# State-space stage reordered: the recurrence begins behind the first input slot, the other slots in halves between its products

**Profiler page.** One profiled execution on the slowest core, in us unless ns is written; L12 is line 12 of the kernel. 1 busy time (PEld: TensorE's weight loads), 2 busy tenths in 40 slices (PEclk: granted clock), 3 DMA queues, 4 the chain that ended last, 5 costly groups with the idle time before them and its releaser, 6 DMA issues.

```text
span 1419.7 us, 28084 instructions
## 1 busy us (share of the span) xinstructions
PE 1344.8 (95%) x11076; PEld 1296.2 (91%) x11076; DVE 693.5 (49%) x1179; ACT 680.5 (48%) x937; POOL 1026.3 (72%) x797
## 2 busy tenths in 40 slices
PE   6889999999999779999999959999999999999999
PEld 5778999999999659999999946999999998999999
DVE  7896565555463775655555585311113354311112
ACT  7424544444655676444446445544435444634442
POOL 1134988888778707888887672888887765788885
PEclk9899999999999789999999977999999999999999
DMA  6401555545447403455554530554554433355440
GB/s 251 178 2 60 202 181 183 185 177 178 148 152 224 176 1 127 178 181 184 188 187 137 193 119 1 178 179 178 182 188 170 149 119 119 123 197 185 177 148 30
DMA packets 33879, 217.07 MB, mean 153 GB/s; under 512 B 3684, under 2 KB 7429, under 8 KB 8197
## 3 DMA queue, kind: packets, MB, share of 16 engines
q1 hardware_dynamic: 29808, 209.05, 41.2%
q10 hardware_dynamic: 3988, 6.85, 1.9%
HBM read 213.26 MB, written 2.62 MB: 152 GB/s over the span
## 4 chain that ended last, share of the span: by engine, by line
PE 60%; POOL 20%; issue 10%; DVE 8%; ACT 2%; DMA 1%; DVEq 0%; POOLq 0%; SPq 0%; ACTq 0%
POOL w_lo L338 19%; PE up L1310 14%; PE up L1311 13%; PE up L1312 13%; PE acc L1310 4%; PE acc L1311 4%; PE acc L1312 4%; PE up L1414 2%; PE side L1317 2%; DVE s_work L901 1%; DVE mix L1196 1%; PE side L1488 1%; DVE mix L1093 1%; DMA ring<-in_stream 1%; DVE mix L1078 1%
## 5 line engine op out<-in xcount | busy, mean ns | idle before, releaser
L338 POOL TENSOR_TENSOR w_lo<-ring,w_hi 128x512 fp32r<-128x512 f32 x764 | 989.1, 1328 | 289.8 <-ACT w_hi L400 288.6
L1310 PE MATMUL up<-opnd,w_hi 128*128 128x256 f32 x2208 | 637.7, 289 | 7.0 <-DVE mix L770 1.7
L1311 PE MATMUL up<-opnd,w_lo 128*128 128x256 f32 x2208 | 625.1, 283 | 0.0
L1312 PE MATMUL up<-opnd,w_hi 128*128 128x256 f32 x2208 | 625.1, 283 | 0.0
L400 ACT ACTIVATE w_hi<-ring 128x2048 fp32r<-128x2048 f32 x193 | 368.2, 1909 | 275.4 <-PE up L1312 215.1
L1310 PEld LDWEIGHTS up<-opnd,w_hi 128*128 128x128 f32 x2208 | 423.8, 192 | 13.4 <-issue 4.4
L1311 PEld LDWEIGHTS up<-opnd,w_lo 128*128 128x128 f32 x2208 | 423.9, 192 | 1.4
L1312 PEld LDWEIGHTS up<-opnd,w_hi 128*128 128x128 f32 x2208 | 423.8, 192 | 0.0
L1310 PE MATMUL acc<-opnd,w_hi 128*128 128x256 f32 x736 | 208.5, 283 | 2.5 <-DVE opnd L992 2.5
L1311 PE MATMUL acc<-opnd,w_lo 128*128 128x256 f32 x736 | 208.3, 283 | 0.0
L1312 PE MATMUL acc<-opnd,w_hi 128*128 128x256 f32 x736 | 208.3, 283 | 0.0
...
## 6 DMA issues: line engine op xcount, KB each, us to landing
ring<-in_stream SPq DMA_DIRECT2D x197, 1024.0 KB, 4.8
...
mix<-in_s_c ACTq DMA_DIRECT2D x1, 1024.0 KB, 14.2
...
```

The source lines that it names most:

```text
L338: ins = nc.gpsimd.tensor_tensor(w_lo[:, b, cols], ring[:, r, cols], w_hi[:, b, cols].bitcast(f32), ALU.subtract)
L1310: MM(o, l_hi, r_hi, start=start, stop=False, skip_group_check=True)
L1311: MM(o, l_lo, r_hi, start=False, stop=False, skip_group_check=True)
L1312: return MM(o, l_hi, r_lo, start=False, stop=stop, skip_group_check=True)
```

**Starting point.**

| | us |
|---|---|
| median of three runs | 1420.57 (1420.54 to 1421.25) |
| the profiled execution | 1421.47, span of its core 1419.7 |
| TensorE busy in the span | 1344.8 (95%) |
| VectorE / ScalarE / GpSimd busy | 693.5 / 680.5 / 1026.3 |
| first scan of the recurrence | starts at 61.55 |
| last `s5_low`, behind which slot 4 ends | ends at 128.70 |

**Computes.**

```python
u = h @ w_in                                   # h = rms_norm(x)
ab = exp((lr + i*li) * dt)                     # one complex number per group and state
bb = f(ab) * b                                 # 64 groups, 64 states, 16 inputs each
# per chunk of 128 tokens: x[t] = ab * x[t-1] + bb @ u[t]
y = real(c @ x) + d_skip * u
g = gelu(y); val, gate = split(g @ w_glu)
x = x + val * sigmoid(gate)
```

**Change tried.**

- SP asks for B and C itself, directly behind slot 0 and ahead of slots 1 to 4. It no longer waits for `s5_cm` before the ring goes on.
- TensorE transposes B first, then does slot 0, then the sum of squares as eight matmuls (`sq_sum` on VectorE goes). Slots 1, 2 and 3 are done in halves of four k, between the recurrence's products.
- VectorE does `turns` for part 0 alone. For parts 1 to 3 ScalarE multiplies (eight 128x128 instructions, `s5_turns`) and rounds (one 128x1024), and VectorE subtracts in one instruction (`less_whole`). The sign of the sine is turned to fit.
- ScalarE no longer packs C: `complex_product` reads it unpacked, in four 64x1024 instructions in place of two 128x1024.
- `evacuate` 1, 2, 3, `less_whole` 2, 3 and `w_low(slot 4)` lie inside the recurrence loop. `s5_output` and `s5_low` come one a turn rather than two every second turn; `s5_output` always reads `side`.
- `s_bn`, `s_t1` and `ssm_x` move into buffers of `w_hi` and `w_lo` (tensor `s5_work`), so ring buffer 0 is free earlier, and the high and low part of slot 4 must wait for C and for slot 3.

```diff
-        s_craw, s_cn = halves(flat(s_cs)[:, 2048:4096]), halves(flat(s_sn)[:, 2048:3072], GDIM)
-        s_t0, s_t1 = halves(flat(s_sn)[:, 3072:4096], GDIM), halves(ring[:, 0, 0:1024], GDIM)
-        s_bt, s_bn = halves(ring[:, 5]), halves(ring[:, 0, 1024:2048], GDIM)
+        s_craw = halves(flat(s_cs)[:, 2048:4096])
+        s_t0, s_t1 = halves(flat(s_sn)[:, 3072:4096], GDIM), halves(s5_work[:, 0, 1, 0:1024], GDIM)
+        s_bt, s_bn = halves(ring[:, 5]), halves(s5_work[:, 0, 1, 1024:2048], GDIM)
+        ssm_x = s5_work[:, 1, 1].rearrange("p (k t) -> p k t", k=KT)
...
+            load(0, slice(0, 1))
+            sp.dma_start(s_in[:, 1], a["s5_b"].rearrange("p r m t -> p r (m t)")).then_inc(dma["s5_mat"], 16)
+            sp.dma_start(s_craw, a["s5_c"]).then_inc(dma["s5_c"], 16)
+            for s in range(1, RING - 1):
                 load(s, slice(s, s + 1))
             sp.wait_ge(sem("k0_ps"), 1)
             load(RING - 1, slice(RING - 1, RING))
-            sp.wait_ge(sem("s5_cm"), 8)
...
-            act.dma_start(s_in[:, 1], a["s5_b"].rearrange("p r m t -> p r (m t)")).then_inc(dma["s5_mat"], 16)
-            act.dma_start(s_craw, a["s5_c"]).then_inc(dma["s5_c"], 16)
...
-            s5_tables(0)
+            def s5_turns(g):
+
+                for q in range(8 * g, 8 * g + 8):
+                    c.up(A(s_cs[:, q], s_tmat, ACT.Copy, scale=w[:, 5, q:q + 1]), "s5_u")
+                act.wait_ge(sem("s5_u"), c.of("s5_u").value())
+                q = slice(8 * g, 8 * g + 8)
+                c.up(A(s_sn[:, q], s_cs[:, q], ACT.Copy, bias=ROUND), "s5_round")
+
             c.wait("s5_bt_ps", 2)
             b_ps = [acc[:, 2 * r:2 * r + 2].rearrange("p a (b c) -> p (a b) c", c=32) for r in range(2)]
             for r in range(2):
                 for h in range(2):
                     part, cols = own(b_ps[r], h)
                     c.up(A(own(s_bn, h)[0][:, r], part[:, :, cols], ACT.Copy, scale=1.0 - 2.0 * r), "s5_bn")
-            c.wait("lam_sum")
-            c.up(A(lam_e, aux[1][:, 0:2], ACT.Exp), "lam_exp")
+            for r in range(2):
+                c.up(A(s_bt[:, r], b_ps[r], ACT.Copy, scale=1.0 - 2.0 * r), "s5_bt")
+            for m in range(KT):
+                c.up(A(sq[:, m], x[:, m], ACT.Square), "sq_ready")
+            s5_tables(0)
             c.wait("eps")
             rms()
-            for r in range(2):
-                c.up(A(s_bt[:, r], b_ps[r], ACT.Copy, scale=1.0 - 2.0 * r), "s5_bt")
-            act.wait_ge(dma["s5_c"], 16)
-            for h in range(2):
-                part, cols = own(s_craw, h)
-                c.up(A(own(s_cn, h)[0], part[:, :, :, cols], ACT.Copy), "s5_cn")
-            s5_tables(1)
-            high_parts_to(START["glu"])
+            c.wait("lam_sum")
+            c.up(A(lam_e, aux[0][:, T:T + 2], ACT.Exp), "lam_exp")
             for r in range(2):
                 c.wait("s5_ab_ps")
                 c.up(A(s_in[:, 0, r], acc[:, 2 * r:2 * r + 2].rearrange("p a b -> p (a b)"), ACT.Copy), "s5_ab_sb")
+            act.wait_ge(dma["s5_t"], 16)
+            s5_turns(1)
+            act.wait_ge(sem("s5_zero"), 2)
+            decay(0)
+            s5_tables(1)
             c.wait("k0_ps")
-            act.wait_ge(sem("s5_zero"), 2)
             for q in range(4):
                 r = slice(32 * q, 32 * q + 32)
                 c.up(A(s_k0[r, :, r], side[r, 0, 0:T].rearrange("p (m c) -> p m c", c=32), ACT.Copy), "k0_sb")
+            act.wait_ge(sem("s5_cm"), 8)
+            s5_turns(2)
+            decay(1)
+            s5_turns(3)
+            decay(2)
             s5_tables(2)
+            high_parts_to(START["glu"])
+            decay(3)
             s5_tables(3)
...
-            for n in range(KT):
+            s5_act(0)
+            for n in range(4, KT):
                 decay(n)
-                if n >= 3 and n % 2:
-                    s5_act(n - 3)
-                    s5_act(n - 2)
+                s5_act(n - 3)
+            s5_act(KT - 3)
...
+                if compact:
+                    also(TTo(s_t0, src, g0, ALU.mult))
+                    step(TTo(s_t1, src, g1, ALU.mult))
+                else:
+                    for h in range(2):
+                        part, cols = own(src, h)
+                        for t, g in ((s_t0, g0), (s_t1, g1)):
+                            also(TTo(own(t, h)[0], part[:, :, :, cols], own(g, h)[0], ALU.mult))
+                    dve.wait_ge(sem("dve_step"), c.of("dve_step").value())
...
-            def turns(g):
-                q = slice(8 * g, 8 * g + 8)
+            def first_turns():
+                q = slice(0, 8)
                 step(TTo(s_cs[:, q], s_tmat.unsqueeze(1).broadcast_to([P, 8, P]),
                          w[:, 5, q].unsqueeze(2).broadcast_to([P, 8, P]), ALU.mult))
                 step(V.tensor_scalar(s_sn[:, q], s_cs[:, q], ROUND, -ROUND, ALU.add, ALU.add))
                 step(TTo(s_sn[:, q], s_cs[:, q], s_sn[:, q], ALU.subtract))
                 c.tell("s5_frac")
 
-            dve.wait_ge(dma["s5_t"], 16)
-            turns(0)
-            turns(1)
+            def less_whole(g):
+
+                q = slice(8 * g, 8 * g + 8)
+                c.wait("s5_round")
+                c.up(STT(s_sn[:, q], s_sn[:, q], -ROUND, s_cs[:, q], ALU.add, ALU.subtract), "s5_frac")
...
-            c.wait("sq_ready", KT)
-            for h in (4, 2, 1):
-                c.up_and_wait(TTo(sq[:, 0:h], sq[:, 0:h], sq[:, h:2 * h], ALU.add), "sq_sum")
+            dve.wait_ge(dma["s5_t"], 16)
+            first_turns()
             c.wait("s5_clear", 2)
             c.wait("s5_bn", 4)
-            complex_product(s_ab[:, 0], s_ab[:, 1], s_bn, 10, 11, ALU.add, ALU.subtract, "s5_ab")
+            complex_product(s_ab[:, 0], s_ab[:, 1], s_bn, 10, 11, ALU.add, ALU.subtract, "s5_ab", True)
+            dve.wait_ge(dma["s5_c"], 16)
+            complex_product(s5_cm[:, 0, 0], s5_cm[:, 1, 0], s_craw, 12, 13, ALU.subtract, ALU.add, "s5_cm", False)
+            c.wait("rstd")
+            evacuate(0)
+            complex_product(s5_cm[:, 0, 1], s5_cm[:, 1, 1], s_craw, 14, 15, ALU.subtract, ALU.add, "s5_cm", False)
             c.wait("lam_exp")
             step(TTo(neg_lam, little[:, 4:5], little[:, 3:4], ALU.subtract))
             step(V.tensor_scalar(neg_lam, neg_lam, -LAM_INIT, None, ALU.add))
-            c.wait("rstd")
-            evacuate(0)
-            c.wait("s5_cn", 2)
-            complex_product(s5_cm[:, 0, 0], s5_cm[:, 1, 0], s_cn, 12, 13, ALU.subtract, ALU.add, "s5_cm")
-            evacuate(1)
-            complex_product(s5_cm[:, 0, 1], s5_cm[:, 1, 1], s_cn, 14, 15, ALU.subtract, ALU.add, "s5_cm")
-            evacuate(2)
-
-            turns(2)
-            turns(3)
-            w_low(START["glu"])
-            evacuate(3)
+            less_whole(1)
...
             s5_products(0)
             for n in range(KT):
                 if n + 1 < KT:
                     s5_products(n + 1)
+                if n in (0, 2):
+                    evacuate(1 + n // 2)
                 s5_scan(n)
+                if n in (1, 2):
+                    less_whole(n + 1)
+                if n == 4:
+                    evacuate(3)
+                if n == 5:
+                    w_low(START["glu"])
+                if n >= 3:
+                    s5_low(n - 3)
                 s5_back(n)
-                if n >= 2 and n % 2 == 0:
+                if n >= 2:
                     s5_output(n - 2)
-                    s5_output(n - 1)
-                if n >= 3 and n % 2:
-                    s5_low(n - 3)
-                    s5_low(n - 2)
+            s5_low(KT - 3)
...
             pe.wait_ge(dma["s5_mat"], 16)
-            for r in range(2):
-                for m in range(KT):
-                    o = acc[:, 2 * r + m // 4, (m % 4) * P:(m % 4) * P + P]
-                    ins = nc.tensor.transpose(o, s_in[:, 1, r, m * P:(m + 1) * P], ident)
-                c.up(ins, "s5_bt_ps")
-            c.wait("lam_exp")
-            c.wait("sq_ready", KT)
-            c.wait("sq_sum", 3)
-            c.up(MM(aux[1][:, 0:T], ones, sq[:, 0], start=True, stop=True), "ssq")
-            whole_slot(S + 1)
-            whole_slot(S + 2)
+            s5_transposed(lambda r, m: s_in[:, 1, r, m * P:(m + 1) * P], "s5_bt_ps")
+            o = whole_bank(S)
+            whole_part(S, o, range(KT), fresh=True)
+            for m in range(KT):
+                square_sum(m, False)
             c.wait("s5_ab", 4)
             c.wait("s5_bt", 2)
-            for r in range(2):
+            s5_transposed(lambda r, m: s_ab[:, r, 4 * m:4 * m + 4].rearrange("p a b -> p (a b)"), "s5_ab_ps")
...
+            o = whole_bank(S + 1)
+            whole_part(S + 1, o, front)
             c.wait("s5_ab_sb", 2)
             s5_in(0)
             s5_in(1)
+            whole_part(S + 1, o, rest)
+            s5_k0()
+            o = whole_bank(S + 2)
+            whole_part(S + 2, o, front)
+            s5_in(2)
+            s5_in(3)
```

(33 more changed lines are left out.)

58 lines of the change are left out of this document (26 added, 32 removed).

**Forecast.** VectorE was taken to set the pace: first scan at 45.6 us, loop 59.9, last back ends at 110.8, tail 8.3, so the last `s5_low` at 119.1 against 128.70; 1420.6 - 9.6 = 1411.0, range 1408.8 to 1416.8.

**Outcome.**

| | before | after |
|---|---|---|
| median of five runs each, us | 1421.25 (1420.54 to 1421.89) | 1413.15 (1412.87 to 1413.46) |
| span of the profiled execution | 1419.7 | 1411.4 |
| first scan starts | 61.55 | 46.46 |
| seven turns, first to last scan | 55.4 | 60.8 |
| last `s5_low` ends (the mark) | 128.70 | 120.31 |

The account below looks back on a forecast made before the run.

Parts of the forecast that it names:

- the second rival: TensorE becomes the bound in part, with one or two low-clock episodes in the wrong place: 1413 to 1418 us, chance 0.14.
- signs named for being wrong: VectorE waiting for `s5_bu` or `s5_y` in the loop, or for `rstd` at 30, or 64x1024 instructions not 1.14 us apart.
- Start of the row: B lands at 11.8 us, TensorE transposes it in 3.5, VectorE's first product on B starts at 17.9 instead of 23.56.
- The rival of B coming late: B competes with slots 1 to 4 and lands near 14.2 us: 1413.4, or 1416 at 17; chance 0.12.
- VectorE to the first scan: From the first product on B, VectorE's instructions sum to 27.7 us, so the first scan starts at 45.6, 15.9 earlier.
- What must be late: What VectorE needs before the first scan is ready in time: `rstd` at 29.7 us for `evacuate(0)` at 30.3.
- The loop: Seven turns of the recurrence take 59.9 us against 55.4, since evacuations, `less_whole` and low parts now stand inside.
- TensorE, the step that failed in size: Half slots of 3.53 us stand between TensorE's products; one low-clock episode of 1.67 is hidden, a second is not.
- The tightest place: On TensorE from the end of back(1) to products(5): 15.4 us of work, VectorE comes 17.5 later, 2.1 to spare.
- The tail: From the last back's end to the last `s5_low`: 8.3 us, including 1.35 more for gelu and high part of tile 5.
- Streams: Slots 5 and 6 asked for near 40 us, the last slot near 92, none read before 119: no cost.
- The slower case: TensorE at its low clock for much of the loop; 1425 us at 40% longer matmuls; chance 0.05.

Follow-up runs that it names:

- e1: The changed kernel, but with ScalarE asking for B and C where it did before, once x and par have landed: 1418.45 us, ratio 0.9985 to the kernel before.
- e9: The changed kernel with C packed by ScalarE in two copies and `evacuate(0)` kept between the two products on C: 1409.52 us, ratio 0.9916 to the kernel before.
- e4: The changed kernel with slots 1 and 2 done whole ahead of the recurrence's first product on TensorE: 1416.64 us, ratio 0.9965 to the kernel before.
- e8: The changed kernel with high part of slot 5 ahead of gelu of tile 5, `w_low` likewise ahead of `s5_low(5)`: 1410.76 us, ratio 0.9931 to the kernel before.
- e12: The changed kernel with five unread matmuls in TensorE's wait ahead of `s5_in(2)` and `s5_in(3)`: 1412.69 us, ratio 0.9938 to the kernel before.

**Why the prediction was right, and where its terms were off.**

The forecast was 1411.0 in a range of 1408.8 to 1416.8, faster by more than 0.2% at 0.91; it came out at 1413.15, 0.57% faster. The mechanism was the one named: B early, a shorter row on VectorE, a longer loop. Beside it the second rival came true in small: one of the signs named for being wrong, VectorE waiting for `s5_bu` in the loop, did come, with 0.85 us (1.04 with the wait for the half slot). By its steps:

- **Start of the row.** B was expected at 11.8 and landed at 12.0; transposes 3.67 for 3.5 (half speed was right); first product on B at 18.34 for 17.9. 0.4 late. The rival of B coming late is out; e1 shows what it would have cost.
- **VectorE to the first scan.** 28.1 for 27.7. The instructions of 64x1024 start 1.14 apart (23.38, 24.52) and the product takes 7.42 for 7.4: cost goes by columns. The one term off is `evacuate(0)`: 1.27 to the next instruction, not 0.83, with 0.58 of waiting for its own end. In the packed form (e9) that wait is 0.15. Why the unpacked form waits longer stays open. The list of what was removed from this stretch counts too much: of the nine instructions of `turns` only six stood behind the first product on B, and `sq_sum` (18.26) stood ahead of it too. The sum doesn't use the list.
- **What must be late.** `rstd` was due at 29.7 and was there at 28.9, needed at 30.8: no wait. ScalarE's table and `s5_in(0)` were in time as well. The margin of half a microsecond was 1.9. e9 shows the next bound: with VectorE 2.4 us earlier, and ScalarE's two copies of C (2.13) ahead of it, it is `rstd`.
- **The loop.** 60.8 for 59.9. Without TensorE's waits it is 59.7 (e1, e4, e8, e9, e12), turn by turn within 0.25 of the forecast. All eight single `s5_low` took 0.42 or 0.43, as predicted from the row at 128.27, and the low part of slot 4 took its 2.3. That a summing GpSimd was what made the pair at 89.02 take 1.83 has a further row for it: in the kernel before a pair at 121.70, with GpSimd idle, took 0.75.
- **TensorE, the step that failed in size.** The text gave one episode at the low clock 1.67 us, from one `s5_out` of 5.34, and called it hidden under 2.1 us to spare. Here an episode covered two `s5_in`, the pair and an `s5_out`: 12.7 for 7.9, 4.8 us. TensorE had 0.88 and 1.33 us of waiting ahead of `s5_out(0)` and `s5_out(1)` to give (e12); `s5_in(5)` still ended 2.2 us later, which used up the spare time and left 1.0 us of waits. The tightest place was also not the one named: without the episode (e12) there are 2.0 us to spare at products(5), for 2.1, but 1.1 at products(6) (`s5_in(6)` ends at 85.11, VectorE comes at 86.23), and there the longest wait came. Also wrong is that "the half slots fill" the idle stretches: one of 2.61 us ahead of `s5_in(2)`, behind the wait for `evacuate(1)`, was made by the change, and e12 shows that it brought the low clock on. That TensorE has less idle time in the loop than before held, but what counted was one wait, not their sum.
- **The tail.** 7.93 for 8.3; e8 shows that 0.8 of it is the order of gelu and high part, for which 1.35 was put on it. This error made up for a quarter of the others.
- **Streams.** No cost, as forecast, though "none is read before 119" is wrong: ScalarE makes the high part of slot 5 at 113.58, and it was asked for behind `s_k0`, which ends at 40.03.
- **The sum.** 0.4 + 0.4 + 0.9 - 0.4 = 1.3 of later mark (120.31 for 119.1, rounding aside; TensorE's waits are the 0.9 of the loop), and the change saved 8.1 for 8.4 at the mark. The rest of the difference is the median of before, 0.7 higher in this comparison than in the runs shown; taken from there, 0.9943 of 1420.57 is 1412.5.
- **The slower case** (TensorE low for much of the loop) wasn't near: its clock was low for some 17 us of 61, and 1.0 us of waiting came of it.
